# A decoder step with expert retrieval: expert rows added in fours on VectorE in some places, singly in others, and the norm in halves

**Profile.** The page is one execution under the profiler, slowest core; times in us unless marked ns, Lnnn a source line. Parts: engine busy times, 40 slices in busy tenths (PEclk is TensorE's granted clock), DMA queues, the critical chain, the costliest instruction groups (busy, mean ns, idle before and its releaser), DMA issues.

```text
span 2073.5 us, 17144 instructions
## 1 busy us (share of the span) xinstructions
PE 1761.0 (85%) x5376; PEld 907.2 (44%) x5376; DVE 1321.4 (64%) x2952; ACT 1074.8 (52%) x2080; POOL 761.9 (37%) x582
## 2 busy tenths in 40 slices
PE   7999985799888999997998777777778778777776
PEld 3599983344344555553553232232322223332222
DVE  1452247888988867756755666667666667666544
ACT  1162024433476442344445666667666667666665
POOL 0000003333323334343324445544555444554663
PEclk9999997899989999998999999999999999999999
DMA  8755649799969999997979999999999999999996
GB/s 279 263 205 198 207 169 398 292 355 385 373 250 351 338 377 386 357 371 289 355 275 372 402 393 416 412 411 398 411 413 415 405 421 401 407 415 416 404 422 281
DMA packets 104659, 730.12 MB, mean 352 GB/s; under 512 B 12956, under 2 KB 13350, under 8 KB 16879
## 3 DMA queue, kind: packets, MB, share of 16 engines
q0 software_dynamic: 82976, 604.02, 73.1%
q1 hardware_dynamic: 20196, 122.34, 16.3%
q10 hardware_dynamic: 1396, 2.67, 0.4%
HBM read 725.92 MB, written 3.06 MB: 352 GB/s over the span
## 4 chain that ended last, share of the span: by engine, by line
PE 49%; DMA 25%; DVE 14%; ACT 8%; issue 3%; POOL 1%; SPq 0%; DVEq 0%; ACTq 0%; POOLq 0%
PE bank L600 25%; DMA t_uv_rows<-in_expert_uv,t_arena 22%; PE v_sum L684 6%; DVE t_uv_rows L1272 6%; PE v_sum L685 6%; PE bank L556 4%; ACT t_uv_rows L855 4%; PE v_sum L679 3%; PE v_sum L680 3%; DMA t_uv_rows<-in_expert_uv,t_idx 2%; DVE t_uv_rows L1280 1%; ACT t_wts L849 1%; PE bank L625 1%; PE bank L577 1%; ACT L847 1%
## 5 line engine op out<-in xcount | busy, mean ns | idle before, releaser
L1272 DVE CUSTOM_DVE_ANT_0 t_uv_rows<-t_uv_rows,t_arena 128x1024 f32<-128x1024 f32 x384 | 468.8, 1225 | 353.4 <-DMA t_uv_rows<-in_expert_uv,t_arena 348.7
L514 POOL DMA_INDIRECT t_uv_rows<-in_expert_uv,t_arena x384 | 500.5, 1303 | 519.7 <-PE v_sum L680 320.8
L600 PE MATMUL bank<-t_arena,t_weights 128*128 128x192 f32 (+1 forms) x2560 | 647.7, 411 | 10.6 <-issue 9.7
L855 ACT ACTIVATE t_uv_rows<-t_uv_rows,t_wts 128x1024 f32<-128x1024 f32 x480 | 551.2, 1148 | 15.6
L600 PEld LDWEIGHTS bank<-t_arena,t_weights 128*128 128x128 f32 x2560 | 454.6, 192 | 214.4 <-issue 67.1
L514 POOL DMA_INDIRECT t_uv_rows<-in_expert_uv,t_idx x192 | 260.2, 1355 | 766.5 <-DVEq L1257 307.0
L847 ACT ACTIVATE t_gelus<-t_dots 128x1 f32<-128x1 f32 x576 | 114.2, 198 | 584.5 <-DVE t_dots L1272 583.7
L684 PE MATMUL v_sum<-t_uv_rows,t_ident 128*128 128x512 f32 (+1 forms) x576 | 318.4, 635 | 115.3 <-DVE t_uv_rows L1280 62.4
L679 PE MATMUL v_sum<-t_uv_rows,t_ident 128*128 128x512 f32 x384 | 220.5, 657 | 161.1 <-ACT t_uv_rows L855 161.1
L685 PE MATMUL v_sum<-t_uv_rows,t_ident 128*128 128x512 f32 (+1 forms) x576 | 302.9, 608 | 0.0
L1272 DVE CUSTOM_DVE_ANT_0 t_uv_rows<-t_uv_rows,t_tok 128x1024 f32<-128x1024 f32 x192 | 230.2, 1220 | 67.6 <-DMA t_uv_rows<-in_expert_uv,t_idx 67.3
(11 more groups left out here) (194 smaller groups left out, 1024.7 us busy)
## 6 DMA issues: line engine op xcount, KB each, us to landing
t_weights<-in_w_in SPq DMA_DIRECT2D x40, 1024.0 KB, 5.2
t_weights<-in_w_ada SPq DMA_DIRECT2D x24, 1024.0 KB, 4.9
t_weights<-in_w_q SPq DMA_DIRECT2D x16, 1024.0 KB, 7.1
t_weights<-in_w_branch_a SPq DMA_DIRECT2D x8, 1024.0 KB, 7.7
t_weights<-in_w_branch_b SPq DMA_DIRECT2D x8, 1024.0 KB, 6.9
t_weights<-in_w_out SPq DMA_DIRECT2D x8, 1024.0 KB, 5.5
t_uv_rows<-in_expert_uv,t_arena POOLq DMA_INDIRECT x384, 9.6
t_weights<-in_keys_t SPq DMA_DIRECT2D x20, 256.0 KB, 6.4
```

Source lines behind the costliest of these rows:

```text
L514: pool.indirect_dma_start(out=row(r), out_offset=None, in_=A["expert_uv"], in_offset=bass.IndirectOffsetOnAxis(ap=idx_of(t)[:, n:n + 1], a ...
L600: ins = nc.tensor.matmul(bank[:, 0:n], w[:, k, j * P:(j + 1) * P], src[:, k, :], start=k == 0, stop=k == KT - 1)
L855: nc.scalar.activation(v, v, ACT.Copy, scale=wts[:, col(r)]).then_inc(scaled_done, 1)
L1272: V.tensor_tensor_reduce(out=u, in0=u, in1=h2_rows(t), scale=1.0, scalar=0.0, op0=ALU.mult, op1=ALU.add, accum_out=dots[:, col(r)]).then_i ...
```

**Old kernel.**

- time, median of 3 runs: 2075.16 us
- the profiled execution: 2075.3 us, span 2073.5 us
- TensorE matmul (PE) busy: 1761.0 us (85%)
- VectorE (DVE) busy: 1321.4 us (64%)
- ScalarE (ACT) busy: 1074.8 us (52%)
- DMA: 730.12 MB, mean 352 GB/s
- chain that ended last: PE 49%, DMA 25%, DVE 14%, ACT 8%

**Computes.**

```python
h = modulate(rmsnorm(x, norm1), sh1, sc1)
x = x + g1 * mixer_block(h, ...)          # projections, pooling, recurrence, merge
h = modulate(rmsnorm(x, norm2), sh2, sc2)
q = (h @ w_q).reshape(n, 8, 2, 128)
s = einsum('nhpd,hpkd->nhpk', q, keys)
# top 16 of each half, then top 16 of the 256 sums: idx, and gsm = softmax(best)
act = gelu(einsum('nd,nhkd->nhk', h, expert_u[idx]))
x = x + g2 * einsum('nhk,nhkd->nd', gsm * act, expert_v[idx])
y = rmsnorm(x, final_norm)
```

**Change tried.** In places 0 to 8, and in places 26, 29, 32 and so on to 47, both rows are scaled by ScalarE and added by TensorE ("lone"). In places 10 to 23 and 48 to 87 two places are joined: VectorE adds four rows in a chain, the first in the place that opens and two more in the place that closes, and TensorE adds one row for the two places. Places 9, 24, 25, the other ones of 26 to 47, and 88 to 95 remain pairs. The norm's multiply (VectorE) and shift (ScalarE) are split into two halves of four blocks each. The last eight queries of the second group go to places 96, 99 and so on to 117, and the packing of the mixer's units counts 3.5 instead of 3.2 us of VectorE for each place.

```diff
+LONE_BEFORE, LONE_AMONG, FOURS = 9, range(26, 48, 3), (48, 88)
+def mode(p):
+    if p < LONE_BEFORE or p >= PAIR0[2] or p in LONE_AMONG:
+        return "lone"
+    if 10 <= p < 24 or FOURS[0] <= p < FOURS[1]:
+        return ("open", "close")[(p - FOURS[0]) % 2]
+    return "pair"
...
-    return [(kind, g, which) for kind in ("norm", "scale", "shift")]
+    return [(kind, g, which) for kind in ("norm", "scale0", "scale1", "shift0", "shift1")]
...
-RATE, DEBT, SAVED = (5.6, 3.2, 4.6), (1.0, 3.0, 5.0), (5.6, 4.0, 4.6)
+RATE, DEBT, SAVED = (5.6, 3.5, 4.6), (1.0, 3.0, 5.0), (5.6, 4.0, 4.6)
...
-    lay([("square", 1, 0)] + norm_units(1, 0), places, 4, 6, 7, 8)
+    lay([("square", 1, 0)] + norm_units(1, 0), places, 4, 5, 6, 7, 7, 8)
...
-    lay(choice_units(1, 1)[2:], places, 38, 40, 42, 43)
+    lay(choice_units(1, 1)[2:], places, 36, 38, 40, 42)
...
-    pack(queries[4:], places, ready + 1)
+    pack(queries[4:8], places, ready + 1)
+    for n, unit in enumerate(queries[8:]):
+        places[PAIR0[2] + 3 * n].append(unit)
...
-    for t, first, last in ((2, PAIR0[2] - 1, PAIR0[3] - 24), ...
+    for t, first, last in ((2, PAIR0[2], PAIR0[3] - 22), ...
...
                 if r >= NROW:
-                    old = (r - NROW) // 2
-                    if r % 2:
-                        pool.wait_ge(summed, old + 1)
-                    elif merged(old):
-                        pool.wait_ge(paired_done, merged_count(old))
+                    old = r - NROW
+                    if old in ADDED:
+                        pool.wait_ge(added, ADDED[old])
                     else:
-                        pool.wait_ge(first_summed, split_count(old))
+                        pool.wait_ge(summed, SUMMED[old])
...
+                for r in (2 * p, 2 * p + 1):
+                    if r not in SUMMED:
+                        continue
+                    if r - 1 in ADDED:
+                        pe.wait_ge(added, ADDED[r - 1])
+                    else:
+                        pe.wait_ge(scaled_done, SCALED[r])
...
-                mark(V.tensor_tensor(h, x, r, ALU.mult), h_scaled, m + 1)
+                four = slice(4 * half, 4 * half + 4)
+                mark(V.tensor_tensor(h[:, four, :], x[:, four, :], r, ALU.mult), h_scaled, 2 * m + half + 1)
...
-            def combine(p):
+            def add_on(r):
+                if r - 1 in ADDED:
+                    dve.wait_ge(added, ADDED[r - 1])
+                else:
+                    dve.wait_ge(scaled_done, SCALED[r])
+                dve.wait_ge(weight_done, r + 2)
+                v = row(r + 1)[:, D:]
+                V.scalar_tensor_tensor(out=v, in0=v, scalar=wts[:, col(r + 1)], in1=row(r)[:, D:], op0=ALU.mult, op1=ALU.add).then_inc(added, 1)
...
                 elif role == "sum":
-                    if merged(PAIR0[g] + b):
-                        combine(PAIR0[g] + b)
+                    p = PAIR0[g] + b
+                    if mode(p) == "close":
+                        add_on(2 * p - 1)
+                    if mode(p) != "lone":
+                        add_on(2 * p)
```

More of the change, by code:

```diff
@@ L40, with row_counts @@
 PAIR0 = tuple(8 * n for n in STEP0)
[L42 to L61, removed]
+LONE_BEFORE, LONE_AMONG, FOURS = 9, range(26, 48, 3), (48, 88)
[5 more added lines that the diff above has]
+    return "pair"
+def row_counts():
+    scaled, added, summed = {}, {}, {}
+    for p in range(PAIR0[-1] + PAIRS_OF[-1]):
+        way, one, two = mode(p), 2 * p, 2 * p + 1
+        if way != "close":
+            scaled[one] = len(scaled) + 1
+        if way == "lone":
+            scaled[two] = len(scaled) + 1
+            summed[one] = len(summed) + 1
+        if way == "close":
+            added[one - 1] = len(added) + 1
+        if way != "lone":
+            added[one] = len(added) + 1
+        if way != "open":
+            summed[two] = len(summed) + 1
+    return scaled, added, summed
+SCALED, ADDED, SUMMED = row_counts()
 VEC = ("norm1", "norm2", "pool_scale", "conv_b", "b_rg", "b_ig", "lru_lambda",
@@ L142 @@
          "lru": (0, 5.3, 0), "mg": (5.4, 0, 0.5), "pool": (0, 3.0, 0), "mix": (2.7, 0, 1.0), "ba": (5.4, 0.5, 0), "bb": (5.4, 1.0, 0),
-         "out": (5.4, 0.5, 0), "square": (0, 0, 0.5), "norm": (5.4, 0.6, 1.8), "scale": (0, 6.2, 0), "shift": (0, 0, 4.9), "tok": (2.2, 0, 2.4),
+         "out": (5.4, 0.5, 0), "square": (0, 0, 0.5), "norm": (5.4, 0.6, 1.8), "scale0": (0, 4.2, 0), "scale1": (0, 1.8, 0), "shift0": (0, 0, 2.5), "shift1": (0, 0, 2.5), "tok": (2.2, 0, 2.4),
          "q": (5.4, 0, 0.5), "ada": (3.4, 0.4, 0), "keytop": (1.0, 3.7, 0), "keyrest": (0, 2.6, 0), "pairtop": (0, 2.3, 0),
          "pairrest": (0, 2.9, 0), "number": (0, 2.6, 1.5), "index": (0, 4.3, 0)}
-RATE, DEBT, SAVED = (5.6, 3.2, 4.6), (1.0, 3.0, 5.0), (5.6, 4.0, 4.6)
+RATE, DEBT, SAVED = (5.6, 3.5, 4.6), (1.0, 3.0, 5.0), (5.6, 4.0, 4.6)
 def before(unit):
@@ L155, in before @@
             "ba": [(("mg", g, 15), 1), (("mix", g, 3), 2)], "out": [(("bb", g, 7), 1)], "norm": [(("square", g, 8 * b), 1)],
-            "scale": [(("norm", g, b), 1)], "shift": [(("scale", g, b), 1)], "xb": [(("shift", g, 0), 1)],
-            "q": [(("shift", g, 1), 1)], "keytop": [(("q", int(g > 1), 4 * b + 3), 1)]}.get(kind, [])
+            "scale0": [(("norm", g, b), 1)], "scale1": [(("scale0", g, b), 1)], "shift0": [(("scale0", g, b), 1)],
+            "shift1": [(("scale1", g, b), 1)], "xb": [(("shift1", g, 0), 1)], "q": [(("shift1", g, 1), 1)], "keytop": [(("q", int(g > 1), 4 * b + 3), 1)]}.get(kind, [])
 def pack(units, places, first):
@@ L201, in schedule @@
 def schedule():
-    norm, scale, shift = norm_units(0, 0)
-    start = [[("ada", 0, i)] for i in range(8)] + [[("modT", 0, 0)], [("ada", 0, 8), ("square", 0, 0)], [norm], [("ada", 0, 9)], [scale], [shift]]
+    norm, *scale = norm_units(0, 0)
+    start = [[("ada", 0, i)] for i in range(8)] + [[("modT", 0, 0)], [("ada", 0, 8), ("square", 0, 0)], [norm], [("ada", 0, 9)]] + [[u] for u in scale]
     start += [[("ada", 0, i)] for i in range(10, 20)] + [[("modT", 0, 1)]] + [[u] for u in mixer_units(0)]
@@ L232, in schedule @@
     queries, choice = query_units(1), choice_units(2, 0)
-    pack(queries[:4] + choice, places, places.index(next(p for p in places if ("shift", 1, 1) in p)) + 1)
+    pack(queries[:4] + choice, places, places.index(next(p for p in places if ("shift1", 1, 1) in p)) + 1)
     ready = next(n for n, p in enumerate(places) if choice[0] in p)
     pack([("tok", 2, 0), ("tok", 3, 0), ("tok", 4, 0)], places, ready - 2)
-    pack(queries[4:], places, ready + 1)
+    pack(queries[4:8], places, ready + 1)
+    for n, unit in enumerate(queries[8:]):
+        places[PAIR0[2] + 3 * n].append(unit)
     assert True
-    for t, first, last in ((2, PAIR0[2] - 1, PAIR0[3] - 24), (3, PAIR0[3] - 24, PAIR0[4] - 20), (4, PAIR0[4] - 20, PAIR0[4] + 40)):
+    for t, first, last in ((2, PAIR0[2], PAIR0[3] - 22), (3, PAIR0[3] - 24, PAIR0[4] - 20), (4, PAIR0[4] - 20, PAIR0[4] + 40)):
         deal([u for y in range(4) for u in choice_units(t, y) if (t, y) != (2, 0)], places, first, last)
@@ L411, in trunk @@
         row_in = [sem(f"row_in{i}") for i in range(NROW)]
-        dot_done, gelu_done, weight_done, scaled_done, paired_done, first_summed, summed = (sem(x) for x in (
-            "dot_done", "gelu_done", "weight_done", "scaled_done", "paired_done", "first_summed", "summed"))
+        dot_done, gelu_done, weight_done, scaled_done, added, summed = (sem(x) for x in (
+            "dot_done", "gelu_done", "weight_done", "scaled_done", "added", "summed"))
         v_read, yfin, ysq, ymean, ystd, yready, tails, out_done = (sem(x) for x in (
@@ L673, in sum_pair @@
                     pe.wait_ge(v_read, t)
[L674 to L685, removed]
+                of_tile = [r for r in SUMMED if 2 * PAIR0[t] <= r < 2 * (PAIR0[t] + PAIRS_OF[t])]
+                for r in (2 * p, 2 * p + 1):
[5 more added lines that the diff above has]
+                        pe.wait_ge(scaled_done, SCALED[r])
+                    v = row(r)[:, D:]
+                    first, last = r == of_tile[0], r == of_tile[-1]
+                    nc.tensor.matmul(v_sum[0:m, 0:512], add, v[:, 0:512], start=first, stop=last)
+                    nc.tensor.matmul(v_sum[0:m, 512:D], add, v[:, 512:D], start=first, stop=last).then_inc(summed, 1)
             for role, kind, g, b in SCHEDULE:
@@ L743, in norm, with shift @@
                 nc.scalar.activation(rstd[:, 0:n], ms[:, 0:n], ACT.Sqrt).then_inc(std_done, 1)
-            def shift(g, which):
+            def shift(g, which, half):
                 s, p, n = sizes(g)
@@ L748, in shift @@
                 act.wait_ge(coef_done, 2 + which)
-                act.wait_ge(h_scaled, 2 * g + which + 1)
-                for k in range(KT):
+                act.wait_ge(h_scaled, 2 * (2 * g + which) + half + 1)
+                for k in range(4 * half, 4 * half + 4):
```

(28 more changed lines are left out.)

**After the run.** New time over old: 0.9858, so faster.

The changed kernel takes 2044.83 us (median of 4 runs, 2042.46 to 2047.37), against 2074.93 us for the kernel before in the same comparison (2071.17 to 2078.55): a ratio of 0.9858, 95% interval 0.9838 to 0.9878. It is 30 us faster; 20 us was forecast.

A forecast was written before the change was run, and what follows sets the result against it. TensorE and the expert gathers were taken to limit together where the change acts. Gains of 8 (fours), 7 (queries), 2 (recurrence), 2 (norm) and 1 us (first nine places) sum to 20 us: 2055 us, range 2037 to 2078 us.

The forecast's parts named there:

- Fours in places 48 to 87: 700 to 920 us: four-row adds take 27 us off TensorE, the DMA engines leave 11 us to be won; 8 us counted.
- The other side's mechanism: Opening places hold their second row longer, delaying gathers; 0.5 us lost in each of 54 places gives about 2082 us; slower: 0.17.
- Moved queries: 1000 to 1092 us: TensorE full, DMA 16 us idle; eight queries moved to places from 96 on return 7 us.
- First nine lone places: Places 0 to 8, rows added by TensorE instead of VectorE: perhaps 1 us gained.
- Lone places in the recurrence: 570 to 620 us: eight lone places take about 10 us from VectorE and cost TensorE 14 us; 2 us counted.
- Halved norm: Norm: ScalarE's 4.88 us shift can begin during VectorE's 3.36 us multiply, gaining about 2 us.

**Why the prediction was right on the side and too small in size.**

The forecast was 2055 us in a range of 2037 to 2078 us; 2044.8 us was measured, 30 us below the 2074.9 us of before, where 20 were summed up. The main cause is that work was taken, stretch by stretch, off the engine that kept the row buffers and so the gathers waiting: row sums off TensorE in places 48 to 87 (9.6 us), eight query products out of a stretch in which TensorE was full (10.1 us), and adds off VectorE in the first nine places (6.4 us). Each of these sizes is a difference of medians and known to some 5 us. Rows and queries add: with both as before, and only the halved norm, the packing and the laying of units (which place each piece of mixer and choice work goes to) changed, the kernel took 2070.1 us, a ratio to before of 0.9992 (0.9973 to 1.0011). Two steps of the sum failed: the first nine places were put far too low, and the lone places in the recurrence too high.

**Fours in places 48 to 87: right in kind and nearly in size.** It was argued that TensorE is relieved of about 27 us there, that the DMA engines at a share of 0.95 leave only 11 us to be won, and that 8 of those come. With these fours alone turned back to pairs the kernel took 2054.45 us, 9.6 us more (13 us by the ratios to before). Places 54 to 80 fell from 184.1 to 174.9 us, while TensorE's busy time fell from 183.98 to 160.29 us and the DMA share rose from 0.96 to 0.98. Cutting an engine's work by 24 us gave 9 us there: the DMA engines stand at 0.98, and the gathers wait for buffers nearly as long as before. Which of the two is the limit, no run separates. The Trainium skill's page "DMA: Bandwidth & Descriptors", section "Where 436 GB/s comes from", puts the ceiling of the DMA ports at 435 GB/s. The trace agrees in so far as it stays below: this stretch moved 389 GB/s, and the fastest of the 40 slices of the changed kernel's profile 423 GB/s.

**The other side's mechanism: real, but a cap and not a loss.** The rival said that a place that opens a four holds its second row until the next place's add, so that gathers start later and 7 us are lost. The trace shows just that loop: in places 54 to 80 the gather queue waits 83.6 us for VectorE's add, where with pairs it had waited 89.6 us for TensorE's sum. One turn of two places takes 13 to 15 us, by gather (7.9 and 9.2 us in the two turns read), dot product (1.2 us), choice work and add (1.3 us). That it limits what the fours bring is read from this chain and not tested alone; that it does not turn it over is shown by the 9.6 us.

**Moved queries: right, 10.1 us instead of 7.** It was argued that 16 us of DMA time stand idle where the late queries run and that 7 return. With the eight queries packed as before, the kernel took 2054.9 us. The ten places from 96 to 106 took 75.8 us with them packed and 57.9 us with them spread, the DMA share going from 0.80 to 0.95; 5 us of it are given back by place 120, where the spread queries share places with two row sums each. The same move alone in the kernel before brought 4.7 us (ratio 0.9975, 0.9958 to 0.9991), so its size is known only as 5 to 10 us, and it may depend on what else is changed (see the halved norm).

**First nine lone places: the step that failed, by its size.** They were put at "perhaps 1" us. With these nine places alone as pairs the kernel took 2051.22 us, 6.4 us more. The 1 us came without a working, although nine adds of 1.28 us are 11.5 us of VectorE. What it left out is what waits for them: a pair's add stands on VectorE behind the choice of experts, and in these places TensorE waited 33.4 us for such adds, up to 15.4 us for one, and the gathers 39.6 us. With lone rows these waits are gone; the gathers wait for TensorE's sums instead (50.1 us, where it had been 16.5), the DMA share goes from 0.91 to 0.98, and the first ten places take 79.0 instead of 87.9 us. Not all of that is a lead on the kernel before, which with pairs, the norm whole and begun a place later took 82.5 us there. By the traces, the halved and earlier norm costs the first ten places about 5 us; places 10 to 24 then take less, with fours or with pairs (101.3 to 103.5 us in the six kernels that have it, against 106.3 and 107.8 in the two that have not).

**Lone places in the recurrence: no gain found, where 2 us were counted.** All the row changes in places 0 to 95 together are worth 16.2 us (2061.0 us with pairs throughout), of which 9.6 and 6.4 are told above; for the early fours and these places 0.2 us remain, which is nothing within the uncertainty. The traces suggest that these places even cost something, though no run took them out alone: places 48 to 54 took 49.7 to 51.1 us in each of the four kernels traced that have them, also in the one with pairs in places 48 to 87, and 42.5 to 43.3 us in the four that have not. In place 47 of the changed kernel the gather queue waited 12.5 us for TensorE's sum, since a lone place frees its buffers only by such sums, which stand behind the place's products on TensorE. The rows of the changed kernel's timeline:

```profile
690.09 4.43 PE L635 MATMUL bank<-t_arena,t_weights 128*128 128x384 f32 x8 [2.52 <-ACT t_arena L830]
...
694.31 5.45 PE L610 MATMUL bank<-t_arena,t_weights 128*128 128x384 f32 x16
...
699.60 1.02 PE L694 MATMUL v_sum<-t_uv_rows,t_ident 128*128 128x512 f32 x2
...
701.75 1.25 POOL L524 DMA_INDIRECT t_uv_rows<-in_expert_uv,t_idx  x1 [12.52 <-PE v_sum L695]
```

**Halved norm: the overlap came, its own gain is open.** About 2 us were counted. The halves of the multiply take 1.76 and 1.75 us where the whole took 3.36 us, and the shift's first half starts 0.56 us after the second multiply's start. But other work of VectorE stands between the halves, and from the multiply's start to the shift's end it is 15.6 us where it was 13.0 us. The Trainium skill's page "VectorE: DVE Perf Modes", section "The TRN2 errata — SBUF-src ops pay a fixed extra latency per instruction", gives (N+151)/0.96 ns for a float32 `tensor_tensor` add of N elements; for this multiply of 1536 elements that would be 1757 ns, and the trace agrees with 1.76 and 1.75 us. The halves cost 0.15 us in sum. With only norm, packing and the laying of units changed, the difference from before (2070.12 against 2073.01 us) is within the uncertainty. Beside the moved queries the same three are worth more: the kernel before with its queries moved took 2068.73 us, and with these three changed as well 2061.0 us, 7.7 us less. The sum had no term for packing and laying, and no run tells them from the halved norm.

**What to carry to other kernels.**

Where buffers go round between a gather and several engines, ask for each stretch which instruction frees the buffer and what stands ahead of it in that engine's order: in this kernel the add is better on TensorE in the first nine places, where VectorE is choosing experts, and on VectorE in places 48 to 87, where TensorE was full. A relieved engine returns only as much as the next limit leaves (here 9 of 24 us), and products with no near deadline are best placed where the transfers already set the pace. To find out where an instruction's removal may pay, read the waits of those who wait for it besides its duration, and then measure: nine adds of 1.28 us are 11.5 us of VectorE, TensorE waited 33.4 us for them, and their removal gave 6.4 us. And measure a part both alone and beside the others: the small changes brought nothing sure alone and 7.7 us beside the moved queries.

**What was not expected of the hardware.**

Two numbers were not foreseen. In two stretches of the changed kernel, of 79 and 175 us, gathers and weight loads together kept the DMA engines at a share of 0.98 and moved 389 to 393 GB/s, although the gathers of these tiles landed only 8.8 us (median) after their issue. And runs of one kernel spread by up to 18 us (2062.3 to 2080.69 us with rows and queries put back), so that even ten runs of it left an interval of about 4 us to either side (0.9973 to 1.0011).
